# Half of each depthwise convolution's arithmetic is moved from VectorE to GpSimd

**Trace summary.** How to read it: one execution, slowest core, us unless ns; L and a number is a source line. 1 busy time by engine, 2 the same in 40 slices (tenths; PEclk the granted TensorE clock), 3 DMA queues, 4 the chain that set the end, 5 groups by cost and what they waited for, 6 DMA issues and landing times.

```text
span 12452.2 us, 117755 instructions; the slowest of 8 cores (12413.6 to 12452.2 us)
## 1 busy us (share of the span) xinstructions
PE 5489.9 (44%) x32952; PEld 3884.4 (31%) x32952; DVE 5166.7 (41%) x12764; ACT 2487.7 (20%) x5537; POOL 741.3 (6%) x1327
## 2 busy tenths in 40 slices
PE   0044444545444544444444544444444444452343
PEld 0033333333333333333333333333333333331122
DVE  4044344444444444434444444444444444445434
ACT  1022222212222212222222222221222222222111
POOL 1100000000000000000000000000000000000000
PEclk9955555555555555555555556565555555555555
DMA  9922222222222222222222222222222222222132
GB/s 105 107 85 83 86 82 80 94 97 94 97 94 97 94 74 81 76 88 84 77 94 97 94 97 94 97 94 80 77 80 88 83 79 87 85 95 84 57 120 96
DMA packets 253958, 1105.11 MB, mean 89 GB/s; under 512 B 21744, under 2 KB 102928, under 8 KB 161680
## 3 DMA queue, kind: packets, MB, share of 16 engines
q0 software_dynamic: 248720, 1088.85, 27.6%
q1 hardware_dynamic: 4608, 8.73, 0.3%
HBM read 1134.15 MB, written 80.20 MB: 98 GB/s over the span
## 4 chain that ended last, share of the span: by engine, by line
PE 31%; DVE 30%; ACT 14%; issue 13%; DMA 9%; DVEq 1%; another core or an unknown queue 1%; ACTq 0%; POOL 0%; POOLq 0%
PE pM L261 21%; DVE acc L267 13%; PE pF L261 7%; DVE ZB L267 5%; ACT L292 4%; DMA ring<-wb_in 2%; DMA ring<-wb_down 2%; DMA wb_up<-w_up 2%; ACT xpf L282 2%; ACT gT L292 2%; PE pT L264 1%; ACT sa L292 1%; DVEq L129 1%; DVE Sh L276 1%; DMA wb_down<-w_down 1%
## 5 line engine op out<-in xcount | busy, mean ns | idle before, releaser
L261 PE MATMUL pM<-hnT,ring 128*128 128x128 bf16 x16864 | 1494.2, 271 | 893.9 <-ACT xpf L282 757.3
L261 PEld LDWEIGHTS pM<-hnT,ring 128*128 128x128 bf16 x16864 | 1417.5, 125 | 977.5 <-issue 970.9
L267 DVE TENSOR_TENSOR acc<-xpf,pp 128x512 f32<-128x512 f32 x1122 | 742.7, 690 | 492.9 <-ACT xpf L282 453.7
L292 ACT ACT_TABLE_LOAD x520 | 667.2, 1283 | 938.5 <-PE pM L261 387.5
L264 PE MATMUL pT<-cstb,gT 128*128 128x128 bf16 x1088 | 135.5, 304 | 1477.5 <-DVE gT L271 1477.5
L267 DVE TENSOR_TENSOR acc<-acc 128x512 f32<-128x512 f32 x1054 | 729.6, 692 | 111.6 <-DVE acc L267 2.3
L261 PE MATMUL pM<-ring,gT 128*128 128x512 bf16 x1496 | 448.6, 462 | 603.8 <-DVE gT L267 404.0
L623 POOL DMA_DIRECT2D ring<-wb_up x374 | 197.7, 529 | 7198.3 <-PE pM L261 7188.2
L264 PEld LDWEIGHTS pT<-cstb,gT 128*128 128x128 bf16 x1088 | 103.6, 137 | 1524.6 <-issue 1524.6
L292 ACT ACTIVATE gT<-h 128x1024 bf16<-128x1024 f32 x119 | 125.7, 1056 | 1564.3 <-DVE st L602 1052.7
L261 PEld LDWEIGHTS pM<-ring,gT 128*128 128x128 bf16 x1496 | 160.1, 113 | 884.4 <-issue 806.0
(11 more groups left out here) (300 smaller groups left out, 10080.7 us busy)
## 6 DMA issues: line engine op xcount, KB each, us to landing
ring<-wb_up POOLq DMA_DIRECT2D x374, 1024.0 KB, 6.1
ring<-wb_in POOLq DMA_DIRECT2D x170, 1024.0 KB, 7.1
ring<-wb_down POOLq DMA_DIRECT2D x204, 768.0 KB, 5.3
ring<-wb_out POOLq DMA_DIRECT2D x68, 1024.0 KB, 8.0
ring<-wb_pg POOLq DMA_DIRECT2D x68, 1024.0 KB, 7.5
ring<-wb_in POOLq DMA_DIRECT2D x34, 1040.0 KB, 12.2
ring<-wb_down POOLq DMA_DIRECT2D x68, 512.0 KB, 6.5
wb_up<-w_up POOLq DMA_DIRECT2D x44, 512.0 KB, 8.6
```

Of the source, the lines that this page charges most:

```text
L261: S.op('pe', lambda e: e.matmul(out, lhsT=lhsT, rhs=rhs, start=start, stop=stop, skip_group_check=skip), r, w, pe_sync=sync)
L267: V(lambda e: e.tensor_tensor(out=out, in0=a, in1=b, op=op), r, w)
L292: A(lambda e: e.activation(out=out, in_=a, func=func, **kw), r, w)
```

**Old kernel.**

| what | value |
|---|---|
| median of 3 runs | 12451.69 us |
| profiled execution: time / span of the slowest core | 12453.74 us / 12452.2 us |
| PE (matmul) busy | 5489.9 us, 44% |
| DVE (VectorE) busy | 5166.7 us, 41%, 12764 instructions |
| ACT (ScalarE) busy | 2487.7 us, 20% |
| POOL (GpSimd) busy | 741.3 us, 6%, 1327 instructions |
| bytes moved by DMA | 1105.11 MB, mean 89 GB/s |
| chain that ended last | PE 31%, DVE 30%, ACT 14%, issue 13%, DMA 9% |
| of it on DVE `acc` | 13% |

**Task.**

```python
def causal_dwconv(x, buf, w):
    width = w.shape[0]
    t = x.shape[1]
    xp = jnp.concatenate([buf.astype(x.dtype), x], axis=1)
    y = xp[:, 0:t] * w[0]
    for j in range(1, width):
        y = y + xp[:, j:j + t] * w[j]
    return y, xp[:, t:]
...
        qkv, buf_qkv = causal_dwconv(z_qkv, conv_qkv[i], dn_conv_w[i])
        qkv = jax.nn.silu(qkv).reshape(bsz, t, 3, DN_HEADS, DN_HEAD_DIM)
...
        hn = rmsnorm(h, norm_ffn[i])
        up, buf_ffn = causal_dwconv(hn @ ffn_w_up[i], conv_ffn[i], ffn_conv_w[i])
        a_ff, b_ff = jnp.split(up, 2, axis=-1)
        h = h + (jax.nn.silu(a_ff) * b_ff) @ ffn_w_down[i]
```

**Modification.** A helper `gtt` records a tensor-tensor instruction for GpSimd. `acc` and `acc2` are each split into two tracked halves of 2 channel groups. In both convolutions the first half is computed by VectorE (`vtt`) and the second by GpSimd (`gtt`), with instructions of 128x256 instead of 128x512. In the feed-forward stage the SiLU reads the first half and the product the second.

```diff
+        def G(fn, r=(), w=()):
+            S.op('pool', fn, r, w)
+
+        def gtt(out, a, b, op, r, w):
+            G(lambda e: e.tensor_tensor(out=out, in0=a, in1=b, op=op), r, w)
...
+        accH = [TB(acc[:, 0:2, :], "acc_a"), TB(acc[:, 2:4, :], "acc_b")]
+        acc2H = [TB(acc2[:, 0:2, :], "acc2_a"), TB(acc2[:, 2:4, :], "acc2_b")]
+        acc.bs = accH[0].bs + accH[1].bs
+        acc2.bs = acc2H[0].bs + acc2H[1].bs
...
             for g in range(3):
-                vtt(av, xs[0], ws[0], ALU.mult, [xpq, ppt[l]], [acc])
-                for j in range(1, 4):
-                    vtt(a2v, xs[j], ws[j], ALU.mult, [xpq, ppt[l]], [acc2])
-                    vtt(av, av, a2v, ALU.add, [acc, acc2], [acc])
+                for hf, ett in ((0, vtt), (1, gtt)):
+                    cs_ = slice(4 * g + 2 * hf, 4 * g + 2 * hf + 2)
...
+                    ett(av, xs[0], ws[0], ALU.mult, [xpq, ppt[l]], [accH[hf]])
+                    for j in range(1, 4):
+                        ett(a2v, xs[j], ws[j], ALU.mult, [xpq, ppt[l]], [acc2H[hf]])
+                        ett(av, av, a2v, ALU.add, [accH[hf], acc2H[hf]], [accH[hf]])
                 act(qkv_b[:, 4 * g:4 * g + 4, :], acc[:], AF.Silu, [acc], [qkv_b])
...
             for blk in range(11):
...
-                vtt(av, xs[0], ws[0], ALU.mult, [xpf, ppt[l]], [acc])
-                for j in range(1, 3):
-                    vtt(a2v, xs[j], ws[j], ALU.mult, [xpf, ppt[l]], [acc2])
-                    vtt(av, av, a2v, ALU.add, [acc, acc2], [acc])
+                for hf, ett in ((0, vtt), (1, gtt)):
+                    qs_ = slice(2 * hf, 2 * hf + 2)
...
+                    ett(av, xs[0], ws[0], ALU.mult, [xpf, ppt[l]], [accH[hf]])
+                    for j in range(1, 3):
+                        ett(a2v, xs[j], ws[j], ALU.mult, [xpf, ppt[l]], [acc2H[hf]])
+                        ett(av, av, a2v, ALU.add, [accH[hf], acc2H[hf]], [accH[hf]])
...
-                act(sa[:], acc[:, 0:2, :], AF.Silu, [acc], [sa])
-                vtt(gT[:, 2 * blk:2 * blk + 2, :], sa[:], acc[:, 2:4, :], ALU.mult, [sa, acc], [gT])
+                act(sa[:], accH[0][:], AF.Silu, [accH[0]], [sa])
+                vtt(gT[:, 2 * blk:2 * blk + 2, :], sa[:], accH[1][:], ALU.mult, [sa, accH[1]], [gT])
```

More of the change, by code:

```diff
@@ L699, in delta @@
             for g in range(3):
[L700 to L709, removed]
-                vtt(av, xs[0], ws[0], ALU.mult, [xpq, ppt[l]], [acc])
-                for j in range(1, 4):
-                    vtt(a2v, xs[j], ws[j], ALU.mult, [xpq, ppt[l]], [acc2])
-                    vtt(av, av, a2v, ALU.add, [acc, acc2], [acc])
+                for hf, ett in ((0, vtt), (1, gtt)):
+                    cs_ = slice(4 * g + 2 * hf, 4 * g + 2 * hf + 2)
+                    if samp:
+                        xq4 = xpq[:].rearrange("p c (b t) -> p c b t", b=16)
+                        xs = [xq4[:, cs_, :, j:j + 8] for j in range(4)]
+                        ws = [dcw[:, cs_, j:j + 1].unsqueeze(3).to_broadcast([128, 2, 16, 8]) for j in range(4)]
+                        av = accH[hf][:].rearrange("p q (b t) -> p q b t", b=16)
+                        a2v = acc2H[hf][:].rearrange("p q (b t) -> p q b t", b=16)
+                    else:
+                        xs = [xpq[:, cs_, j:j + 128] for j in range(4)]
+                        ws = [dcw[:, cs_, j:j + 1].to_broadcast([128, 2, 128]) for j in range(4)]
+                        av, a2v = accH[hf][:], acc2H[hf][:]
+                    ett(av, xs[0], ws[0], ALU.mult, [xpq, ppt[l]], [accH[hf]])
+                    for j in range(1, 4):
+                        ett(a2v, xs[j], ws[j], ALU.mult, [xpq, ppt[l]], [acc2H[hf]])
+                        ett(av, av, a2v, ALU.add, [accH[hf], acc2H[hf]], [accH[hf]])
                 act(qkv_b[:, 4 * g:4 * g + 4, :], acc[:], AF.Silu, [acc], [qkv_b])
@@ L1067, in ffn @@
                     acopy(xpf3[:, :, 2:130], pm3, [pm], [xpf])
-                    xs = [xpf3[:, :, j:j + 128] for j in range(3)]
-                    ws = [cw[:, :, j:j + 1].to_broadcast([128, 4, 128]) for j in range(3)]
-                    av, a2v = acc[:], acc2[:]
                 else:
@@ L1073, in ffn @@
                     acopy(xpf4[:, :, :, 2:10], pm[:].rearrange("p (q b t) -> p q b t", q=4, b=16), [pm], [xpf])
[L1074 to L1077, removed]
-                vtt(av, xs[0], ws[0], ALU.mult, [xpf, ppt[l]], [acc])
-                for j in range(1, 3):
-                    vtt(a2v, xs[j], ws[j], ALU.mult, [xpf, ppt[l]], [acc2])
-                    vtt(av, av, a2v, ALU.add, [acc, acc2], [acc])
+                for hf, ett in ((0, vtt), (1, gtt)):
+                    qs_ = slice(2 * hf, 2 * hf + 2)
+                    if not samp:
+                        xs = [xpf3[:, qs_, j:j + 128] for j in range(3)]
+                        ws = [cw[:, qs_, j:j + 1].to_broadcast([128, 2, 128]) for j in range(3)]
+                        av, a2v = accH[hf][:], acc2H[hf][:]
+                    else:
+                        xs = [xpf4[:, qs_, :, j:j + 8] for j in range(3)]
+                        ws = [cw[:, qs_, j:j + 1].unsqueeze(3).to_broadcast([128, 2, 16, 8]) for j in range(3)]
+                        av = accH[hf][:].rearrange("p q (b t) -> p q b t", b=16)
+                        a2v = acc2H[hf][:].rearrange("p q (b t) -> p q b t", b=16)
+                    ett(av, xs[0], ws[0], ALU.mult, [xpf, ppt[l]], [accH[hf]])
+                    for j in range(1, 3):
+                        ett(a2v, xs[j], ws[j], ALU.mult, [xpf, ppt[l]], [acc2H[hf]])
+                        ett(av, av, a2v, ALU.add, [accH[hf], acc2H[hf]], [accH[hf]])
                 if not samp:
```

**Predicted.** The prediction took each feed-forward block to become a serial loop of load, matmuls, copy and GpSimd's convolution. 3200 us for the loop and 300 for the down-projection gave 12452 + 3500 = 15950 us, range 15100 to 16900.

**Outcome.** Run time went up by 23.0%.

The kernel with the change takes 15320.31 us (median of 8 runs, 15286.83 to 15348.53), the kernel before in the same comparison 12452.81 us (8 runs, 12448.69 to 12458.11). The ratio is 1.2301, 95% interval 1.2288 to 1.2314: 2867 us slower. The profiled execution took 15319.69 us, its slowest core 15318.2 us.

The account below looks back on a forecast made before the run.

Parts of the forecast that it names:

- The serial loop: Feed-forward block: load 6.1 us, matmuls 3.6, copy 0.6, GpSimd's five instructions 4.3, handovers 0.6; 15.2 us instead of 5.83.
- The number of times: Feed-forward stages: 10 blocks of 11 have their load behind a convolution, in 34 stages, 9.4 us more each: 3200 us.
- The down-projection: End of each feed-forward stage: its loads start only after the last convolution, adding 8 to 10 us per stage, 300 us.
- q/k/v convolution: The other split convolution: next loads needed much later, halves gain nothing at twice VectorE's price; no change.
- The other side: Both convolutions: loads stay hidden, 374 blocks gain 1.3 us each, about 670 us in all, 11780 us; faster: chance 0.03.

**Why the prediction was right, and what in it was off.**

The prediction was right, in its mechanism as well: about 28% slower was forecast (15950 us, range 15100 to 16900) and 23% measured (15320.31 us), towards the lower end of the range.

The main cause of the slowdown is that GpSimd, which issues every load of weights in the order of its list, now has arithmetic in that list ahead of the next block's load. So load, matmuls, copy and convolution follow one another in each feed-forward block where they overlapped before. The ten steps between the eleven blocks of a stage take 2769 us more over the 34 stages, of the 2866 us by which the profiled span grew. The cause was shown from two sides. With the loads put ahead of the arithmetic and the split convolution kept as it is, the kernel took 12382.2 us, 0.63% under the kernel before (12464.76 us in that comparison). With all convolutions left on VectorE and a GpSimd multiplication of one column put in the load's way, it took 14077.66 us, 12.95% over it.

**The serial loop.** The step "load, then matmuls, then copy, then GpSimd's five instructions, then the next load" was seen as forecast: 13.65 us in one block of the profile after, against 5.83 before, and 14.1 against 6.0 in the mean of all 340 steps. Its sum of 15.2 us was too high. The load was put at 6.1 us, the median to landing in the kernel before; in the loop the median was 5.2 us, and 5.42 us went by from the issue to the first matmul in that block. The five GpSimd instructions were put at 4.3 us (twice VectorE's time each); alone they measured 0.61 us for a multiplication and 0.72 us for an addition, and in the loop 3.92 us passed from the first of them to the issue of the load. The loads themselves did not become slower beside GpSimd's arithmetic: with the loads put ahead and the split kept their median was 6.0 us.

**The number of times.** Ten steps of eleven in 34 stages, as forecast. The 340 steps take 8.1 us more each (forecast: 9.4), so 2769 us and not 3200.

**The down-projection.** Forecast were 8 to 10 us more per stage, 300 us in all. Measured from the last copy of a stage to the second addition into `h`: 25.74 us after (7731.06 to 7756.80) and 22.47 before (6298.57 to 6321.04) in the two stages read, and 118 us more over all 34 stages (914.1 against 796.1), 3.5 us each. The first wait was there, but in the stage read the four loads that GpSimd then issued at once were there as PE needed them (22 matmuls in 7.36 us without a break), and the four loads behind them took no longer than before (5.35 to 7.32 us, before 5.25 to 7.32). The median to landing of these 768 KB loads rose from 5.3 to 6.2 us all the same: of the four issued at once, the second and third landed later (medians of 6.0 and 7.5 us, before 4.7 and 4.4).

**The sum.** The loop and this term are the sizes that were off, by about 430 us and 180 us. Everything else, q/k/v convolution included, was put at no change and got 21 us shorter. Together these make the 630 us between forecast and measurement.

**The other side.** The prediction's strongest rival was that the loads stay hidden and the split then gains about 670 us. With the loads put ahead, the gain was 82 us. Two things make up what is missing, and the larger is GpSimd's own price. That rival took GpSimd's half to be over as soon as VectorE's, but GpSimd's five instructions alone take 3.66 us, as long as VectorE's five whole ones before (3.68 us), and the product needs both halves. With the loads put ahead and VectorE's half left out, the kernel took 12198.89 us in one run, 266 us under the kernel before. So about 400 us of the 670 are not there even when nothing runs beside GpSimd. The last 183 us (12382.2 less 12198.89) come with both halves at work: VectorE's 128x256 instructions take 0.42 us alone, as forecast, but 0.64 to 0.67 us beside GpSimd, hardly less than the 0.69 us of a whole 128x512 instruction before, and GpSimd's five take 3.97 us instead of 3.66. The prediction did not foresee that the engines hold each other up. In the changed kernel it cost little, since GpSimd's half ended later and set the load. With VectorE's half alone, GpSimd's left out, the kernel took 11777.49 us in one run, close to the 11780 us of that rival: this is what halving VectorE's work would be worth if the other half cost nobody anything.

**What to carry to other kernels.**

Before arithmetic is put on an idle engine, look at what that engine issues. An engine that mostly waits, as GpSimd with its 9399.9 us of waits for ring buffers, may be the one that keeps the loads ahead, and an instruction that depends on the current block, put in its list ahead of the next block's load, ends the prefetch; one column of arithmetic per block was enough here to cost 1613 us. If the work must go there, put the loads for later blocks ahead of it in the list, and measure what the instructions take on that engine, alone and beside the other engine, before a gain is counted: here GpSimd's half took as long as VectorE's whole.

**What the runs showed of the hardware.**

In these runs VectorE and GpSimd hold each other up when both work on f32 operands in SBUF, very unevenly. Five VectorE instructions of 128x256 take 2.34 us alone, with GpSimd's half left out (first start to last end, 6238.79 to 6241.13), and 3.55 us beside GpSimd (7606.45 to 7610.00); GpSimd's five take 3.66 us alone, with VectorE's half left out (6476.44 to 6480.10), and 3.97 beside VectorE (7606.61 to 7610.58). Very short instructions show it best: a VectorE copy of 8 columns took 0.675 us on average instead of 0.164 and ended at 7610.61, where GpSimd's last addition had just ended (7610.58). The other way round, where one GpSimd multiplication of one column was put into each block of the kernel before, it took between 0.185 and 0.703 us, with a median of 0.701, beside VectorE instructions of 0.69 us.

The Trainium skill's page GPSIMD Engine Reference (1. Specifications) says that GpSimd's SBUF interfaces are shared with VectorE and contended by VectorE instructions with two SBUF inputs; the trace agrees, with 0.425 us becoming 0.637. The Trainium skill's page SBUF — State Buffer (Terms) says that the shared ports are held for the full instruction and that the loser fully blocks. By the recorded durations the exclusion is not as complete as that: the means alone add up to 5 x 0.42 + 3 x 0.609 + 2 x 0.722 = 5.4 us for the ten instructions of a block, and both halves together took 4.13 us (7606.45 to 7610.58). No run here shows which part of a recorded duration holds the ports.
